# RWKV-7 and dilated attention layer: two projection chunks made in PSUM bank 7, and VectorE's output norm of the last pair placed behind the masks of later groups

**Trace summary.** The page is one execution under the profiler, slowest core; times in us unless marked ns, Lnnn a source line. Parts: engine busy times, 40 slices in busy tenths (PEclk is TensorE's granted clock), DMA queues, the critical chain, the costliest instruction groups (busy, mean ns, idle before and its releaser), DMA issues. The chain is left out here.

```text
span 1547.5 us, 31641 instructions
## 1 busy us (share of the span) xinstructions
PE 1472.6 (95%) x13452; PEld 989.4 (64%) x13452; DVE 641.6 (41%) x1489; ACT 457.6 (30%) x971; POOL 53.9 (3%) x57
## 2 busy tenths in 40 slices
PE   7999999999998998999999999999999999997998
PEld 4566675675674576767776745555868778763443
DVE  5565456455543235253443432337341111113664
ACT  4524346246232325041331411122111111112344
POOL 0000000000000000000000000001100101002110
PEclk9999999999998999999999999999999999998999
DMA  6100101101101255353453490034999999995221
GB/s 210 31 30 4 43 18 59 44 5 45 58 12 59 87 166 221 126 206 151 166 192 126 178 358 37 28 134 154 391 351 374 377 375 378 375 394 169 96 91 48
DMA packets 58881, 246.18 MB, mean 159 GB/s; under 512 B 8544, under 2 KB 19312, under 8 KB 48880
## 3 DMA queue, kind: packets, MB, share of 16 engines
q1 hardware_dynamic: 48192, 207.73, 36.2%
q0 software_dynamic: 6176, 22.02, 4.5%
q10 hardware_dynamic: 4368, 14.36, 2.4%
HBM read 209.87 MB, written 29.76 MB: 155 GB/s over the span
## 5 line engine op out<-in xcount | busy, mean ns | idle before, releaser
L535 PE MATMUL banks<-h,w 128*128 128x352 f32 (+1 forms) x528 | 173.2, 476 | 0.0
L535 PEld LDWEIGHTS banks<-h,w 128*128 128x128 f32 x528 | 96.3, 190 | 55.4 <-issue 2.6
L2302 PEld LDWEIGHTS banks<-cache,we 128*128 128x128 f32 x1088 | 123.4, 192 | 11.8 <-issue 7.2
L2302 PE MATMUL banks<-cache,we 128*128 128x96 f32 (+1 forms) x1088 | 124.7, 275 | 3.4 <-DVE cache L2640 3.4
L2640 DVE COPY cache<-banks 128x512 f32<-128x512 f32 (+1 forms) x54 | 31.6, 627 | 219.3 <-PE banks L2281 219.0
L2945 PE MATMUL banks<-we,unT 128*128 128x512 f32 x256 | 111.6, 593 | 1.4 <-DVE unT L2879 1.4
L2224 PE MATMUL banks<-cache,mixed 128*128 128x512 f32 x256 | 111.5, 593 | 1.0 <-PEq L1603 1.0
L1665 PE MATMUL banks<-h,w 128*128 128x352 f32 (+1 forms) x288 | 88.4, 469 | 0.0
L2945 PEld LDWEIGHTS banks<-we,unT 128*128 128x128 f32 x256 | 47.9, 190 | 59.3 <-issue 57.7
L2224 PEld LDWEIGHTS banks<-cache,mixed 128*128 128x128 f32 x256 | 48.0, 190 | 58.5 <-issue 58.5
L2324 PE MATMUL banks<-we,gated 128*96 128x512 f32 (+2 forms) x192 | 79.5, 595 | 0.0
(11 more groups left out here) (459 smaller groups left out, 2461.3 us busy)
## 6 DMA issues: line engine op xcount, KB each, us to landing
we<-in_weg SPq DMA_DIRECT2D x24, 1024.0 KB, 16.0
we<-in_weu SPq DMA_DIRECT2D x24, 1024.0 KB, 20.1
we<-in_wed SPq DMA_DIRECT2D x24, 1024.0 KB, 21.3
cache<-in_vcj SPq DMA_DIRECT2D x4, 5120.0 KB, 15.8
cache<-in_kcj SPq DMA_DIRECT2D x3, 5120.0 KB, 15.9
cache<-in_weg SPq DMA_DIRECT2D x8, 1024.0 KB, 15.8
cache<-in_weu SPq DMA_DIRECT2D x8, 1024.0 KB, 19.2
cache<-in_wed SPq DMA_DIRECT2D x8, 1024.0 KB, 19.9
```

Source lines behind the costliest of these rows:

```text
L535: mm = pe.matmul(out[:, 0:w], w3[:, KIND[q], kd, :], g.uT[:, kd, a:a + w], start=(kd == 0), stop=(kd == KD - 1))
L2302: mm = pe.matmul(bank[6 + u % 2][:, 128 * (2 * a + f):128 * (2 * a + f) + CAPS[e]], weights[load_of[e] % NW][a][:, k, 128 * f:128 * f + 12 ...
```

**Timings so far.**

| | us |
|---|---|
| median of 3 runs (lowest to highest) | 1551.65 (1547.06 to 1552.47) |
| the profiled execution's span | 1547.5 |
| PE busy in it | 1472.6 (95%) |
| VectorE (DVE) busy | 641.6 (41%) |
| ScalarE (ACT) busy | 457.6 (30%) |
| weight load of TensorE (PEld) | 989.4 (64%) |

**Task.**

```python
u = _rmsnorm(h, norm_mix)
proj = u @ w_in                      # r, k, v of RWKV, three loras, then q, k, v of attention
Pm = Pf + (prev - Pf) * mu           # token shift: r, k, v
S = S * w_t + (S a_t) b_t + v_t k_t  # scan over tokens, per head
y = S r_t
yn = (y - mean) * rsqrt(var + LNX_EPS) * lnx_w + lnx_b
out = (yn + bonus) * g               # bonus = sum(r * k * r_k) * v
```

**Patch.** The third column chunk of v moves from bank 0 to bank 7, its eight matmuls are split 6 + 2 around the first two parts of the inverse, and the waits for its copy (`v_ev`) move from ahead of the first inverse part to the part h = 3. ScalarE copies it out, and VectorE shifts it, correspondingly later. The third query chunk of attention (`("q", 2)`) goes to bank 7 instead of bank 6, with a wait for the read of the norm's centre bank instead of for the gate product. In the last pair, VectorE's norm operations stand behind the masks of later groups.

```diff
--- before.py
+++ after.py
@@ -343,6 +343,7 @@
 
 
         EB, OB, MB = (4, 6), (5, 7), (2, 3)
+        LAST_V = OB[1]
         PARTS = 30
         kind_of = lambda h: ("t", "z", "x")[h // 2 % 3]
         level = lambda h: h // 6
@@ -399,7 +400,7 @@
                 found += [("r", n, j + 1) for n in (1, 2)] + [("v", n, j + 1) for n in range(2)]
             return found
 
-        job_bank = lambda j, q, n: n if (j, q) == (-1, "k") else 3 if (j, q, n) == (-1, "r", 0) else next(4 + i % 3 for i, z in enumerate(jobs(j)) if z[:2] == (q, n))
+        job_bank = lambda j, q, n: n if (j, q) == (-1, "k") else 7 if (j, q, n) == (J - 1, "q", 2) else 3 if (j, q, n) == (-1, "r", 0) else next(4 + i % 3 for i, z in enumerate(jobs(j)) if z[:2] == (q, n))
 
         s = g.sems["rwkv"] | g.sems["early"]
         free = (s["b_free0"], s["b_free1"])
@@ -573,13 +574,15 @@
                         pe.wait_ge(g.qkv_in, 16)
                         pe.wait_ge(s["b_xev"], PER["x"] * J)
                         pe.wait_ge(s["b_tev"], PER["t"] * J)
-                    if kd == 0 and at_ >= 3:
-                        qb, nb, pb = todo[at_ - 3]
+                    if kd == 0 and (i, n) == (0, 2):
+                        pe.wait_ge(s["d_sq"], 3 * (J - 2) + 1)
+                    elif kd == 0 and at_ >= 3:
+                        qb, nb, pb = ("g", 0, J - 2) if (i, n) == (1, 2) else todo[at_ - 3]
                         if pb is None:
                             pe.wait_ge(s["t_ev"], 3 * (qb == "h") + nb + 1)
                         else:
                             pe.wait_ge(s[qb + "_ev"], 3 * pb + nb + 1)
-                    mm = pe.matmul(bank[4 + at_ % 3][:, 0:w], wqkv[:, kd, i, :], g.uT[:, kd, a:a + w], start=(kd == 0), stop=(kd == KD - 1))
+                    mm = pe.matmul(bank[job_bank(J - 1, "qh"[i], n)][:, 0:w], wqkv[:, kd, i, :], g.uT[:, kd, a:a + w], start=(kd == 0), stop=(kd == KD - 1))
                     if kd == KD - 1:
                         mm.then_inc(s["t_mm"], 1)
 
@@ -793,6 +796,8 @@
                             mm = pe.transpose(bank[EB[sub]][:, 128 * i:128 * i + 128], both(x[:, 8 * sub + 2 * i:8 * sub + 2 * i + 2, :]), g.ident[:, :])
                     elif kind == "z":
                         pe.wait_ge(s["b_tev"], PER["t"] * j + 2 * lv + sub + 1)
+                        if h == 3:
+                            pe.wait_ge(s["v_ev"], 3 * j + 3)
                         for i in range(8):
                             c = 8 * sub + i
                             o = slice(CW * (i // 2), CW * (i // 2) + CW)
@@ -863,14 +868,13 @@
 
                     if j < J:
                         products_am(j)
-                        if jp is not None:
-                            wait_read(pe, jp, NS - 2)
-                        project("v", 2, j, bank[0], range(KD))
+                        project("v", 2, j, bank[LAST_V], range(0, 6))
+                        parts(2)
+                        project("v", 2, j, bank[LAST_V], range(6, KD))
                     if jp is None:
                         for p in range(PARTS // 2):
-                            parts(2)
-                            if p == 0:
-                                pe.wait_ge(s["v_ev"], 3)
+                            if p:
+                                parts(2)
                             for n in early_after(p):
                                 slot(0, 2 * n)
                                 slot(0, 2 * n + 1)
@@ -878,10 +882,6 @@
                     wait_read(pe, jp, NS - 2)
                     wait_read(pe, jp, NS - 1)
                     pe.wait_ge(s["a_query"], jp + 1)
-                    if j < J:
-                        pe.wait_ge(s["v_ev"], 3 * j + 3)
-                        pe.wait_ge(s["b_init"], 2 * j + 2)
-                    parts(2)
                     for c in range(NCH):
                         step_u(jp, c)
                         parts(1)
@@ -976,7 +976,6 @@
                     out("r", 2)
                     out("v", 0)
                     out("v", 1)
-                    shift_out(0, "v", 2, bank[0])
 
                 def slot_out(j, z):
                     x = at[z]
@@ -1129,8 +1128,6 @@
                         side(("wt", 2))
                     if j == J - 1:
                         attention_out(2)
-                    if ahead:
-                        shift_out(jn, "v", 2, bank[0])
 
                 def inverse_turned(j, h):
                     sub, lv = h % 2, level(h)
@@ -1150,6 +1147,8 @@
                         del todo[:n]
 
                     parts(2)
+                    if j + 1 < J:
+                        shift_out(j + 1, "v", 2, bank[LAST_V])
                     for c in range(NCH):
                         act.wait_ge(s["c_u"], NCH * j + c + 1)
                         act.activation(uv[0:64, c, :, :], g.banks[0:64, 0:2, 0:E], ACT.Copy).then_inc(s["c_uev"], 1)
@@ -1175,6 +1174,8 @@
                         for p in range(PARTS // 2):
                             inverse_turned(0, 2 * p)
                             inverse_turned(0, 2 * p + 1)
+                            if p == 0:
+                                shift_out(0, "v", 2, bank[LAST_V])
                             for n in early_after(p):
                                 early_out(n)
                     between(j)
@@ -1375,6 +1376,9 @@
                         keys(jn, 2)
                     if own:
                         pairs_of(2)
+                    if own and not ahead:
+                        last_of("z16", 1)
+                        pairs_of(3)
                     if behind and own:
                         dve.wait_ge(s["n_landed"], 32 * (jp + 1))
                         dve.scalar_tensor_tensor(out=cen[:, :], in0=cen[:, :], scalar=param("lnx_w", jp), in1=norm_spread, op0=ALU.mult,
@@ -1384,6 +1388,9 @@
                             dve.wait_ge(s["d_bc"], n + 1)
                             dve.scalar_tensor_tensor(out=cen[:, a:a + w], in0=cen[:, a:a + w], scalar=param("lnx_w", jp),
                                                      in1=bank[NORM_SPREAD[n]][:, 0:w], op0=ALU.mult, op1=ALU.mult)
+                    if own and not ahead:
+                        last_of("x16", 1)
+                        pairs_of(4)
                     if behind:
                         dve.drain()
                         dve.scalar_tensor_tensor(out=cen, in0=cen, scalar=param("lnx_b", jp), in1=bon[jp % 2][:, :], op0=ALU.add, op1=ALU.add)
@@ -1399,9 +1406,9 @@
                     if ahead:
                         dve.wait_ge(s["a_root"], jn + 1)
                         dve.reciprocal(key_rows, key_rows).then_inc(s["a_rec"], 1)
-                    if own:
+                    if own and ahead:
                         last_of("z16", 1)
-                    if own:
+                    if own and ahead:
                         pairs_of(3)
                     if ahead:
                         shift_in(jn, "r", 1)
@@ -1484,12 +1491,13 @@
                         dve.memset(st[:, 0, :], 0.0).then_inc(s["c_sev"], 1)
                     if j < J:
                         first_parts(j)
-                        shift_in(j, "v", 2).then_inc(s["a_v"], 1)
                     if jp is None:
                         for p in range(PARTS // 2):
                             parts(2)
                             for n in early_after(p):
                                 early_out(n)
+                                if n == 0:
+                                    shift_in(0, "v", 2).then_inc(s["a_v"], 1)
                         return
                     parts(2)
                     for c in range(NCH):
@@ -1499,6 +1507,8 @@
                             dve.wait_ge(s["c_faded"], NC * jp + c + 1)
                             dve.scalar_tensor_tensor(out=st[:, (c + 1) % 2, :], in0=bank[2][:, SC], scalar=chunk_gain[:, jp % 2, c:c + 1],
                                                      in1=faded[:, :], op0=ALU.mult, op1=ALU.add).then_inc(s["c_sev"], 1)
+                        if c == 0 and j < J:
+                            shift_in(j, "v", 2).then_inc(s["a_v"], 1)
                         parts(1)
                         if j == J:
                             for z in ROTATED.get(c, ()):
```

**Effect.** New time over old: 0.9894, so faster.

The changed kernel took 1535.28 us (median of 4 runs, 1530.78 to 1536.86) beside 1550.41 us (4 runs) for the kernel before: a ratio of 0.9894, 95% interval [0.9875, 0.9913]. In a second timing, with 5 runs of it beside 17 of the kernel before, it took 1534.21 against 1549.3 us, 0.990 [0.9885, 0.9915]. So it is about 15.1 us faster. 8.5 us had been forecast.

What follows compares the result with a forecast made beforehand. TensorE, nearly always busy, was taken to set the RWKV stage's pace. Gains of 5.5 + 1.5 + 1.5 = 8.5 us, with about half a us added for the earlier median, gave 1542.5 us, 8 times in 10 between 1537.5 and 1548.5.

Steps and rivals of the forecast that it cites:

- The last pair's wait: Attention's third query chunk, last pair: TensorE's 5.50 us idle for the gate product in bank 6 goes with bank 7; 5.5 us.
- the masks would not become the next wait: Last pair: VectorE's masks no longer queue behind the norm, so they should not hold TensorE next; no size of its own.
- The slow clock behind that wait: Matmuls after the query chunk's idle: most should stay at 2.4 GHz instead of 1.2 GHz; estimated 1.5 us.
- The value chunk: Start of a pair's inverse, three times: 1.42 us idle for ScalarE's copy; only 0.5 us counted per pair, 1.5 us in all.
- The forecast's way to the other side: VectorE delays state steps over 1 us per pair, cos/sin tables land late, slow clock moves: about 1553 us, not faster.

**Why the prediction was right in direction and too small.**

The forecast was 8.5 us; 15.1 us were measured. The main cause of the gain is idle time of TensorE in the RWKV stage that is gone, 5.8 us of it at one chunk of the last pair; the forecast had that step right, and missed on the value chunk and on a wait for program code. By terms:

**The last pair's wait: forecast 5.5 us, right.** The third query chunk used to wait 5.50 us for a gate product that VectorE made behind a norm factor coming through DRAM. It is gone, and the lead grew by 5.8 us there. With bank 7 alone and VectorE's order as before, an idle stretch of 3.43 us came back one group later, at a mask behind the norm, and that trace gained 1.8 us across the last pair, where bank and order together gained 6.7. The order is thus needed for the whole gain, as the forecast assumed when it said the masks would not become the next wait. (By time, 3.9 and 5.5 us, the two can't be told apart.)

**The slow clock behind that wait: forecast 1.5 us, measured 1.0 us.** The granted clock of the 10 us from 490 us was 0.77; in the kernel after it is 1.00 in the two stretches from 480 to 500 us. The step is right and its size half as large again as measured. The last pair's part alone took 5.5 us off the time.

**The value chunk: forecast 1.5 us, and this is the step that failed.** The chunk's result used to hold up TensorE for 1.51, 1.42 and 1.42 us in pairs 1 to 3. The forecast counted 0.5 us for each of them and nothing for pair 0. At the chunk, pairs 0 to 3 gained 0.7, 1.4, 1.1 and 1.4 us, 4.6 us in all, and the same to 0.1 us in two more traces (the whole change again, and this part alone). With the value chunk's part alone the kernel took 1544.57 against 1549.93 us, 0.9964 [0.9947, 0.9982]. The forecast saw the wait go, but charged about 0.9 us of each back for ScalarE's copy of the chunk and for VectorE's shift ahead of a mask. In the trace the last matmuls of the chunk, a state step and an inverse part cover most of ScalarE's copies (0.30 us of waiting left), and the late shift costs 0.18 us before one weight load of an inverse part.

**The wait that the forecast didn't have: 1.7 us.** In pair 3 of the kernel before TensorE stood idle for 1.56 us with no semaphore behind it. A block of its program code came only at 424.94 us, at the end of a 1.5 MB weight load (420.46 to 425.81 us). The value chunk's part makes the load start at 417.92 us, and the block slips in at 417.88. When the load alone was delayed to 435.69 us, the block came at 421.87 us and 0.30 us of the wait were left, but one of 2.50 us appeared at 442.99 us, behind the load's new place; the time stayed at 1.0002 [0.9991, 1.0013]. So most of the wait is caused by the load. The change escapes it by 0.04 us between the two starts in its profile and by 0.25 us in a second profile of the same kernel (418.16 against 418.41). That is little, but it held in each of the three traces that split the chunk around the transposes; with the eight matmuls in one piece the wait was there (2.44 us). A shorter wait for code, 0.48 us in pair 1, is in the trace of the kernel before and not in that of the kernel after; of three other kernels with the old value chunk one shows it (0.35 us) and two don't, so it is no gain of the change.

The Trainium skill's page "Runtime: NRT & Kernel Launch", section "Instruction fetch mechanics", says that each engine streams its program in 16 KiB blocks over a DMA queue of its own while it executes, and that the cost is mostly hidden. The trace agrees on the blocks (every packet of q8, the queue whose packets go with TensorE's pace, has 16,384 bytes); that it is hidden held in the pairs of the kernel after and not in those of the kernel before, with its 1.56 us.

**The sum.** Main cause: idle time of TensorE in the RWKV stage, 5.8 us at the query chunk (and 1.0 us of slow clock), 4.6 us at the value chunks and 2.2 us of late code (1.7 in pair 3 and 0.5 in pair 1). These make 13.6 us, less 0.3 us lost on the way, against 13.2 us between the spans. Of the 5.1 us that the trace has over the forecast, 3.1 are the value chunk and 2.2 the code.

Two things aren't settled. By the medians the kernels with one part each took 5.4 and 5.5 us off and the whole change 15.1; by the spans of the profiled executions the parts took 7.0 and 6.3 and the whole 13.2 and 13.3, so there they add up. At the end of the RWKV stage the whole change leads the kernel before by 13.2 us and the parts by 6.6 and 4.5; the last-pair part alone had a late-code wait of 2.51 us there, with half clock behind it, that the value part takes away, but from the end of the experts on that trace gained 1.7 us more. So how much more than its parts the whole is worth stays open. And some 2 us lie between the medians and the spans: short half-clock stretches lie at other places from run to run (one trace of the changed kernel has them at 458 and 540 us, the other has neither).

The forecast's way to the other side didn't come about: VectorE's late shift cost 0.18 us of waiting in pair 3, and the cos and sin tables for attention's rotations were issued at 492.4 us against 492.6 before, with TensorE 13 us further on, and no wait of TensorE stands behind them.

**What to carry to other kernels.**

When a copy is taken off TensorE's path, charge its cost only where the other engine's chain is longer than the work that TensorE has in between: write both chains out with the rows' durations, and count every pair, the first too. Here 0.30 us of waiting were left where 0.9 had been charged. A wait that the profile calls "issue" in a fully unrolled program should be looked up in the DMA view: if a block of code lands at the end of a large load, the load may hold it up (moving the load tells), and moving work by a microsecond or two can remove the wait or lengthen it (here 1.56 us became none, or 2.2 to 2.5). Moving a result to a free bank pays in full only together with the consumer's order (here 1.8 us in the trace without it, 6.7 with it), since the engine that was late for the bank is still late for what comes next.

**What the runs showed of the hardware.**

- A 1.5 MB load that took 5.4 us of DMA time delayed the fetch of program code: the blocks came at the end of the load (424.94 us in the kernel before, 440.72 us with the load issued later), and TensorE idled 1.56 us in the kernel before and 2.2 to 2.5 us in four variants. Not every block inside the load is late for TensorE: one at 422.58 us in the kernel after, with the load from 417.92 to 423.90 us, had no wait behind it. In all five traces with such a wait TensorE goes on 2.2 to 2.5 us after the code packet starts. When a block was asked for isn't in the trace, so where it waited stays open.
- Waits of like length left the clock alone or not. Behind the code wait of 2.51 us (the last pair alone) TensorE ran at half clock until 434.7 us, a stretch of 6.8 us with the wait's end; behind those of 2.50, 2.44 and 2.22 us in three other variants, and of 1.56 us in the kernel before, the granted clock was 1.00 for the next 7 us.
